# The first two slabs of a down projection: six free PSUM banks first for both, the two late banks afterwards for both

### What is the reference?

```python
def conv_ffn(h, up, conv_w, conv_b, down):
    u = causal_dwconv(h @ up, conv_w, conv_b)     # 1024 -> 5632, three taps
    gate, val = jnp.split(u, 2, axis=-1)
    return (jax.nn.silu(gate) * val) @ down       # 2816 -> 1024
```

### What was edited?

In before, D0 goes through all eight banks, with a wait ahead of each bank pair of up, and D1 follows through all eight. In after, D0 takes the six banks 6, 7, 2, 3, 4, 5 with the first two waits; D1 takes the same six; then comes the wait for `u_done` 22; then D0 takes banks 0 and 1, and D1 takes banks 0 and 1. Each slab raises `slab_used` behind its last pair, D0 first. From D2 on all is as before.

```diff
-    def slab_rows(n, order=range(KT), free={}):
+    def slab_rows(n):
         rows_ready(n)
-        for m in order:
-            if m in free:
-                pe.wait_ge(k.u_done, free[m])
+        for m in range(KT):
             last = row_part(n, m, False)
         last.then_inc(k.slab_used, 1)
...
     last_up = [2 * (p % 3) + v for p in range(FT - 3, FT) for v in range(2)]
-    for kk in range(FT - 2):
-        if kk == 0:
-            slab_rows(D0, (6, 7, *last_up), {last_up[2 * i]: FT - 2 + i for i in range(3)})
-        else:
-            slab_rows(D0 + kk)
+    for kk in range(2):
+        rows_ready(D0 + kk)
+        for m in (6, 7, *last_up[:4]):
+            if kk == 0 and m in (last_up[0], last_up[2]):
+                pe.wait_ge(k.u_done, FT - 2 + (m == last_up[2]))
+            row_part(D0 + kk, m, False)
+    pe.wait_ge(k.u_done, FT)
+    for kk in range(2):
+        for m in last_up[4:]:
+            last = row_part(D0 + kk, m, False)
+        last.then_inc(k.slab_used, 1)
+    for kk in range(2, FT - 2):
+        slab_rows(D0 + kk)
     tail_rows(D0 + FT - 2)
```

### Where does the old version spend its time?

One profiled execution on the slowest core, in us unless ns is written; L12 is line 12 of the kernel. 1 busy time (PEld: TensorE's weight loads), 2 busy tenths in 40 slices (PEclk: granted clock), 3 DMA queues, 4 the chain that ended last, 5 costly groups with the idle time before them and its releaser, 6 DMA issues.

```text
span 630.9 us, 10571 instructions; the slowest of 8 cores (626.5 to 630.9 us)
## 1 busy us (share of the span) xinstructions
PE 606.6 (96%) x3963; PEld 510.9 (81%) x3963; DVE 418.0 (66%) x882; ACT 338.7 (54%) x706; POOL 11.6 (2%) x26
## 2 busy tenths in 40 slices
PE   6999989999999999999999999989999999999995
PEld 5798879897979798989999999989999988333341
DVE  3787878686867777575568999897656462134452
ACT  4574783737474654545565765766547251133341
POOL 0000000000000000000010000000003000000000
PEclk8999899999999999999999999999999999999998
DMA  8835364444536261699758678687770945899992
GB/s 221 293 92 177 91 165 100 136 108 126 139 97 161 73 173 61 185 334 342 248 160 257 209 209 236 203 249 234 225 223 18 270 132 138 277 281 310 338 318 91
DMA packets 37804, 121.44 MB, mean 192 GB/s; under 512 B 4408, under 2 KB 8698, under 8 KB 37754
## 3 DMA queue, kind: packets, MB, share of 16 engines
q1 hardware_dynamic: 33482, 116.50, 60.3%
q10 hardware_dynamic: 4272, 4.28, 3.0%
HBM read 120.43 MB, written 0.33 MB: 191 GB/s over the span
## 4 chain that ended last, share of the span: by engine, by line
PE 68%; DVE 14%; ACT 7%; issue 5%; DMA 4%; SPq 0%; DVEq 0%; ACTq 0%
PE ps L305 10%; PE ps L320 10%; PE ps L724 9%; PE ps L299 5%; PE ps L297 5%; PE ps L298 5%; PE ps L321 4%; PE ps L563 3%; DMA more<-in_slabs 3%; DVE cv L1511 3%; DVE fwlo L275 3%; PE ps L663 2%; PE ps L591 2%; PE ps L584 2%; PE ps L408 2%
## 5 line engine op out<-in xcount | busy, mean ns | idle before, releaser
L297 PE MATMUL ps<-hs,whi 128*128 128x512 f32 x192 | 78.0, 406 | 0.0
L299 PE MATMUL ps<-hs,wlo 128*128 128x512 f32 x192 | 75.3, 392 | 0.0
L298 PE MATMUL ps<-hs,whi 128*128 128x512 f32 x192 | 75.2, 392 | 0.0
L320 PE MATMUL ps<-hs0h,fwhi 128*128 128x388 f32 x232 | 69.0, 366 | 0.6 <-DVE fwlo L275 0.6
L1239 DVE SCALAR_TENSOR_TENSOR cacc<-xbc,par,cacc 128x511 f32<-128x511 f32 (+3 forms) x96 | 63.8, 666 | 6.1 <-ACT cacc L859 3.8
L305 PE MATMUL ps<-hw,raw 128*128 128x194 f32 (+1 forms) x384 | 67.3, 331 | 0.0
L305 PEld LDWEIGHTS ps<-hw,raw 128*128 128x128 f32 x384 | 65.3, 192 | 0.6
L321 PE MATMUL ps<-hs0h,fwlo 128*128 128x194 f32 x232 | 58.6, 252 | 0.0
L275 DVE TENSOR_TENSOR fwlo<-more,fwhi 128x1024 fp32r<-128x1024 f32 x39 | 47.1, 1221 | 16.9 <-ACT fwhi L269 16.9
L320 PE MATMUL ps<-fh,fwhi 128*128 128x384 f32 x176 | 52.8, 372 | 2.0 <-DVE u L1481 2.0
L269 ACT ACTIVATE fwhi<-more 128x1024 fp32r<-128x1024 f32 x39 | 41.1, 1053 | 19.1 <-PE ps L321 19.1
(11 more groups left out here) (245 smaller groups left out, 1169.9 us busy)
## 6 DMA issues: line engine op xcount, KB each, us to landing
raw<-in_slabs SPq DMA_DIRECT2D x112, 512.0 KB, 6.8
more<-in_slabs SPq DMA_DIRECT2D x104, 512.0 KB, 7.3
csb<-cs_scratch ACTq DMA_DIRECT2D x8, 514.0 KB, 6.6
h<-in_x SPq DMA_DIRECT2D x8, 256.0 KB, 9.6
par<-in_par SPq DMA_DIRECT2D x1, 306.0 KB, 10.8
rows<-in_rows SPq DMA_DIRECT2D x1, 256.0 KB, 3.6
out<-down SPq DMA_DIRECT2D x2, 128.0 KB, 2.3
wdt<-in_wdt SPq DMA_DIRECT2D x1, 128.0 KB, 4.0
```

The costliest lines, as they stand in the source:

```text
L297: pe.matmul(ps[:, bank, :], wh, k.hs[:, c, 0, :], start=(c == 0), stop=False)
L298: pe.matmul(ps[:, bank, :], wh, k.hs[:, c, 1, :], start=False, stop=False)
L299: return pe.matmul(ps[:, bank, :], wl, k.hs[:, c, 0, :], start=False, stop=(c == KT - 1))
L320: pe.matmul(ps[:, bank, 0:2 * width], k.fwhi[i][:, w], halves, start=start, stop=False, skip_group_check=True)
```

### What were the times without the change?

| what | value |
|---|---|
| median of 3 runs | 630.99 us (630.48 to 632.43) |
| the profiled execution's own time | 632.73 us |
| its span on the slowest core (core 6) | 630.9 us |
| spans of the eight cores | 626.5 to 630.9 us |
| mean granted TensorE clock of the cores | 0.988 to 0.996 |
| PE busy | 606.6 us, 96% of the span |
| DVE busy | 418.0 us, 66% |
| ACT busy | 338.7 us, 54% |
| DMA | 121.44 MB, mean 192 GB/s |

### Faster or slower?

The edit hardly moved the run time (-0.42%).

The changed kernel took 629.22 us (median of 8 runs, 627.83 to 629.70; mean 629.1) against 630.99 us for the kernel before on the same chip (median of 7 runs, 630.42 to 633.23; mean 631.6). The ratio is 0.9958, 95% interval 0.9942 to 0.9975: some 2.6 us less, between 1.6 and 3.7. A second measurement, made beside the experiments, gave 0.9967 (0.9956 to 0.9979), some 2.1 us. The forecast of 2.30 us lies in both intervals. Both stand clear of no change at all, but both reach across the border of 0.3% that the prediction had drawn: the times alone do not say on which side of it the gain lies.

The account below looks back on a forecast made before the run. PE was taken to set the pace around the change, its 2.04 us wait and the clock fall behind it counting. 1.74 + 1.57 - 0.28 - 0.61 - 0.12 = 2.30 us off 630.99 gives 628.7 us, range 627.4 to 631.0.

Parts of the forecast that it names:

- The gap: PE's 2.04 us wait ahead of bank 0: six pairs of D1 fill 1.74 us, some 0.3 stays idle.
- The clock: Behind that wait PE's clock fell to 1.2 GHz; with 0.3 us idle no fall was expected, gain 1.57 us.
- My first rival: The clock behind the wait falls all the same: gain 1.74 us, 629.25 us, chance 0.08.
- D2 late: PE wants D2 at 425.96, but its low part on DVE lets it start at 426.24: cost 0.28 us.
- D3 late: PE wants D3 at 428.62, but its low part in DVE's order lets it start at 429.23: cost 0.61 us.
- The restarts: PE's restarts at D2 and D3 each cost 0.06 us more than a pair in a stream, together 0.12.
- D4 just in time: PE wants D4 at 431.61; its last operand, `down_low(4)`, ends at 431.37, so no wait.
- The sum: Gain up to D4's first pair: 1.74 + 1.57 - 0.28 - 0.61 - 0.12 = 2.30 us.
- The bounds of 1.74 to 2.45: Gain up to D4: 1.74 us with the clock lost, 2.45 with 0.05 latencies and no restart cost.
- To the end: Behind D4 everything is released by other engines' work, so the 2.30 us reach the kernel's end in full.
- The second rival: Loads filling the DMA queues in the last 90 us set the end: 631.0 us, no change, chance 0.11.
- The third, a late release of D0: D0's late release holds ACT's high part of D4, making the kernel slower; release at 434 gives 633.8 us; chance 0.03.

Follow-up runs that it names:

- the second experiment: Kernel before with 8 small unused products ahead of the wait for bank 0; D0 to D4 11.41 us on core 0, against 13.02.
- the first experiment: Kernel before with 14 small unused products ahead of the wait for bank 0; ratio to before 0.9994 (0.9984 to 1.0005).
- The third experiment: Changed kernel with only one, two or three pairs of D1 ahead of the wait, not six; with three, ratio to before 0.9959 (0.9946 to 0.9972).
- the fourth: Changed kernel with f_product 20 and 21 moved behind D5's low part on DVE and ACT's table load eight slabs on; ratio to before 0.9957 (0.9943 to 0.9972).
- the fourth experiment without the moved table load: Changed kernel with f_product 20 and 21 moved behind D5's low part, ACT's table load left in place; D4 10.45 to 10.48 us after D0.
- the repeated second experiment: Kernel before with 8 small unused products ahead of the wait for bank 0, run again for its time; ratio to before 0.9989 (0.9980 to 0.9998).
- the last: As the fourth, plus 6 more small products ahead of the second layer's up projection; ratios to before 0.9952 and 0.9966.

### Why was the prediction right, and where not?

*The gap.* Six pairs in the 2.04 us, 0.3 left: measured 0.30 to 0.32.

*The clock.* The size, 1.57, was measured at 1.61 by the second experiment. That the clock would hold was right on 8 of 8 cores, twice. The evidence given for it was weaker than I took it: the gap of 1.49 us was followed by a fall of the clock on two cores in the first experiment. My first rival, the clock lost all the same, has D4 at 432.17, which is 11.36 us after D0. After has 10.73, at a clock of 1.00, with gaps of 0.32 and 0.47. Small idle times between groups of matmuls that make the clock swing, as the Trainium skill has them ("TensorE: Matmul & The Clock Gate", "A second HAM failure mode: psum-queue depth-cycling"), did not show at this place.

*D2 late.* Here a term was mis-sized. I put 0.28; it is 425.48 less the wanted 425.31 = 0.17. I took 0.14 us from the end of L275 to PE's pair by the row with the same producer, but it was 0.05 (425.43 to 425.48), the value of the other row.

*D3 late.* 0.61 expected, 428.48 - 427.85 = 0.63 measured, by luck in part: two errors met. The latency was 0.06 in place of 0.14, which made D3 earlier; but D2 had started 0.09 earlier too, so PE wanted D3 earlier by as much. The third experiment shows that three pairs earn all that six do, and the fourth that DVE's order ahead of D3's low part is what holds D3 back.

*The restarts.* The first pair behind a wait took 0.37 us both times, so each restart cost 0.085 more than a pair of 0.285. I had put 0.06 each, 0.12 for both, and it was 0.17.

*D4 just in time.* Nearly. Its operand was ready at 430.71, and the pair came 0.15 us later at 430.86, where PE wanted 430.84. So D4 has no room left: the fourth experiment without the moved table load shows that it would be the next to bind. D4's first pairs, too, took some 0.05 us more than pairs in a stream, which I had left out.

*The sum.* 2.30 expected for D0 to D4; on core 0 of the two profiles 13.02 - 10.73 = 2.29, and 2.24 at the end of down. Term by term it is 1.71 for six pairs at 0.285, 1.61 for the clock, less 0.17, 0.63, 0.17 for the restarts and 0.02 at D4: 2.33, and the small rest is rounding. Against the forecast the moved pairs were 0.03 too high, the clock 0.04 too low, D2 0.11 too dear and the restarts 0.05 too cheap. So the mechanism was as forecast, but the agreement to 0.01 us is luck. The bounds of 1.74 to 2.45 held it. The median came to 629.22 us where I had 628.7: the medians differ by 1.8 us, the means by 2.5, and both intervals hold 2.3.

*To the end.* Nothing was given back. The second rival, a last stage bound by DMA, is out: that stage was as long as before and began earlier. The third, a late release of D0, is out as well: ACT began D4's high part at 428.13, 4.67 us behind L1487 as in before, and did not wait for PE.

### To carry to other kernels

A gap in which PE stands idle has two prices, its own length and what a fallen clock costs afterwards. Here the second was as large as 1.6 us for 2.0 us of idle time, and it is won back by shortening the gap, even with work of no use. The gap has to become short enough: at 1.75 us seven of eight cores still lost the clock, at 1.47 none did. Work pulled forward over a wait gains only until PE runs into the next operand: write down when each of the following ones is ready. Here three pairs earned as much as six.

### What did the runs show of the hardware?

Gaps of the same length are not always followed by the same clock. After 1.73 to 1.76 us seven of eight cores fell to 1.2 GHz and one did not; after 1.49 us ahead of the second layer two of eight fell in one execution and none in the other traces that have this gap; after 1.46 to 1.49 us ahead of bank 0 none of eight did.

PE's stream of these pairs has two paces at the same granted clock of 1.00. In the same kernel some cores need 0.290 us a pair from D4 on and others 0.285, so that D4's first pair to the last of down takes 41.5 or 40.7 us. The second run of the changed kernel shows it: D4's first pair, the last of down, and a window of L320 alone for the clock (columns: length, PE, weight loads, clock, DMA), first core 0, with 40.73 us, then core 1, with 41.53:

```profile
429.42 0.41 PE L320 MATMUL ps<-fh,fwhi 128*128 128x384 f32 x1
...
470.15 0.36 PE L320 MATMUL ps<-fh,fwhi 128*128 128x384 f32 x1
...
435.00:465.00 30.00, 30.00 (x106) 19.76 (x106) 1.00 0.82 251
...
430.65 0.42 PE L320 MATMUL ps<-fh,fwhi 128*128 128x384 f32 x1
...
472.18 0.36 PE L320 MATMUL ps<-fh,fwhi 128*128 128x384 f32 x1
...
435.00:465.00 30.00, 30.00 (x105) 19.46 (x104) 1.00 0.82 251
```

It was core 6 in before and core 2 in after, three cores in the repeated second experiment and none in the last. D0's six pairs ahead of the wait run at 0.290 on every core. Behind the wait most cores are at 0.285, but with three pairs moved ahead six of the eight stay at 0.290 until D3. What decides it was not tried.
